# Encoder trunk on one core: a quartered first weight unit with x loaded first, the last down weights split by output half, the test for a second round moved behind the last weight splits, and a fourth place for split weights

**Profiler page.** How to read it: one execution, slowest core, us unless ns; L and a number is a source line. 1 busy time by engine, 2 the same in 40 slices (tenths; PEclk the granted TensorE clock), 3 DMA queues, 4 the chain that set the end, 5 groups by cost and what they waited for, 6 DMA issues and landing times.

```text
span 1477.3 us, 18462 instructions
## 1 busy us (share of the span) xinstructions
PE 1452.9 (98%) x6628; PEld 1201.6 (81%) x6628; DVE 1155.9 (78%) x888; ACT 965.4 (65%) x768; POOL 8.8 (1%) x20
## 2 busy tenths in 40 slices
PE   8999999999999999999999999999999999999997
PEld 7888788887888888888888888888888888887885
DVE  5647655457657888988988888898898898887887
ACT  5444544446355677777777777777777777776775
POOL 1000000000000000000000000000000000000000
PEclk9999999999999999999999999999999999999999
DMA  9644655555445399999999999999999999998993
GB/s 380 223 171 142 226 179 193 183 187 199 155 171 181 139 368 368 371 372 375 362 356 363 372 368 359 374 372 355 369 368 370 360 377 353 368 370 327 351 366 128
DMA packets 62334, 442.04 MB, mean 299 GB/s; under 512 B 7040, under 2 KB 7040, under 8 KB 9424
## 3 DMA queue, kind: packets, MB, share of 16 engines
q1 hardware_dynamic: 60624, 435.87, 78.7%
q0 software_dynamic: 1664, 5.55, 1.1%
HBM read 440.35 MB, written 1.05 MB: 299 GB/s over the span
## 4 chain that ended last, share of the span: by engine, by line
PE 94%; DVE 2%; ACT 2%; issue 1%; DMA 1%; SPq 0%; DVEq 0%; ACTq 0%
PE bank L1193 30%; PE bank L1195 29%; PE bank L1194 29%; PE bank L1491 2%; DVE w_lo L707 1%; DMA x_res<-x 1%; ACT w_hi L367 1%; PE bank L1201 0%; PE bank L1300 0%; PE bank L1289 0%; PE bank L1527 0%; PE bank L1529 0%; PE bank L1391 0%; ACT hT_hi L378 0%; PE bank L1309 0%
## 5 line engine op out<-in xcount | busy, mean ns | idle before, releaser
L707 DVE TENSOR_TENSOR w_lo<-raw,w_hi 128x2048 fp32r<-128x2048 f32 x413 | 940.1, 2289 | 240.2 <-ACT w_hi L367 239.1
L367 ACT ACTIVATE w_hi<-raw 128x2048 fp32r<-128x2048 f32 x413 | 790.3, 1916 | 215.3 <-PE bank L1195 210.7
L1193 PE MATMUL bank<-w_hi,hT_hi 128*128 128x512 f32 x1360 | 539.9, 397 | 7.5 <-DVE w_lo L707 3.4
L1195 PE MATMUL bank<-w_hi,hT_lo 128*128 128x512 f32 x1360 | 531.5, 391 | 0.0
L1194 PE MATMUL bank<-w_lo,hT_hi 128*128 128x512 f32 x1360 | 530.7, 390 | 0.0
L1193 PEld LDWEIGHTS bank<-w_hi,hT_hi 128*128 128x128 f32 x1360 | 256.1, 188 | 62.3 <-issue 4.6
L1195 PEld LDWEIGHTS bank<-w_hi,hT_lo 128*128 128x128 f32 x1360 | 255.8, 188 | 54.5
L1194 PEld LDWEIGHTS bank<-w_lo,hT_hi 128*128 128x128 f32 x1360 | 256.4, 189 | 50.9
L1193 PE MATMUL bank<-w_hi,gT_hi 128*128 128x512 f32 x536 | 210.0, 392 | 0.0
L1195 PE MATMUL bank<-w_hi,gT_lo 128*128 128x512 f32 x536 | 208.8, 390 | 0.0
L1194 PE MATMUL bank<-w_lo,gT_hi 128*128 128x512 f32 x536 | 208.6, 389 | 0.0
(11 more groups left out here) (164 smaller groups left out, 586.0 us busy)
## 6 DMA issues: line engine op xcount, KB each, us to landing
raw<-units_b SPq DMA_DIRECT2D x336, 1024.0 KB, 7.1
raw<-units_a SPq DMA_DIRECT2D x77, 1024.0 KB, 4.8
gain_post<-gains POOLq DMA_DIRECT2D x4, 512.0 KB, 4.1
gain_pre<-gains POOLq DMA_DIRECT2D x3, 512.0 KB, 4.9
x_res<-x SPq DMA_DIRECT2D x2, 512.0 KB, 8.9
gain_pre<-ln_gb POOLq DMA_DIRECT2D x2, 512.0 KB, 6.7
out<-x_res SPq DMA_DIRECT2D x4, 256.0 KB, 2.6
ws<-w_spatial POOLq DMA_DIRECT2D x2, 256.0 KB, 7.6
```

Of the source, the lines that this page charges most:

```text
L367: nc.scalar.activation(w_hi[:, like % SPLIT, :], raw[:, like % RAW, :], ACT.Copy).then_inc(hi_ready, 1)
L707: nc.vector.tensor_tensor(w_lo[:, like % SPLIT, :], raw[:, like % RAW, :], w_hi[:, like % SPLIT, :].bitcast(F32), ALU.subtract).then_inc(l ...
L1193: nc.tensor.matmul(dst, xh, wh, start=start, stop=False)
L1195: return nc.tensor.matmul(dst, xl, wh, start=False, stop=stop)
```

**Old kernel.**

| what | value |
|---|---|
| time, median of 3 runs | 1479.39 us |
| the profiled execution's own time | 1479.08 us |
| its span in the trace | 1477.3 us |
| TensorE products, busy | 1452.9 us, 98% |
| VectorE busy | 1155.9 us, 78% |
| ScalarE busy | 965.4 us, 65% |
| mean granted TensorE clock | 0.994 |
| DMA, mean over the span | 299 GB/s |
| VectorE split of one unit, mean | 2.289 us, 413 times |
| ScalarE split of one unit, mean | 1.916 us, 413 times |
| one product of 128 x 512 in the chain that ended last | 0.23 us |
| ScalarE square of one bank, from one to the next at the end | 0.78 us |

**Task.**

```python
def swiglu(h, w1, w3, w2):
    a = jnp.einsum('...d,df->...f', h, w1)
    b = jnp.einsum('...d,df->...f', h, w3)
    return jnp.einsum('...f,fd->...d', jax.nn.silu(a) * b, w2)
...
    out = jnp.zeros_like(t)
    for e in range(N_EXPERTS):
        out = out + gate[:, e:e + 1] * swiglu(t, w1[e], w3[e], w2[e])
...
    for l in range(DEPTH):
        h = rms_norm(x, pre_mix_g[l])
        y = token_mixer(h, w_in[l], w_fourier[l], w_gmlp[l], w_out[l], w_spatial[l], b_spatial[l],
                        gmlp_ln_g[l], gmlp_ln_b[l])
        x = x + rms_norm(y, post_mix_g[l])
        h = rms_norm(x, pre_ffn_g[l])
        y = swiglu(...) if l % 2 == 0 else moe_swiglu(...)
        x = x + rms_norm(y, post_ffn_g[l])
```

**Change tried.**

- x is loaded first, each half with a semaphore of its own; the identity comes between, the other constants after the fourth unit. The first unit comes in four quarters, each split and multiplied by itself. The first gain comes as one row and is spread over the partitions by a product with a row of ones. TensorE runs blank products before that. The other early loads of GpSimd's queue wait for x. The squares of x move behind the first splits.
- ScalarE and VectorE read the flag for a second round behind the whole last expert's splits, and no longer ahead of it.
- The last two down units are cut by output half instead of by rows, so that the first half of the output is complete one unit earlier; its eviction, its giving back and its squares come ahead of those of the second half.
- In the last expert the split weights have four places: the two token tiles `tok_hi` and `tok_lo` are the fourth.

```diff
@@ -38,6 +38,8 @@
 DENSE_AT = MIX_UNITS
 MOE_AT = 2 * MIX_UNITS + DENSE_UNITS
 ROUND_UNITS = NE * EXPERT_UNITS
+END_UNIT = MOE_AT + ROUND_UNITS
+FOUR_AT = END_UNIT - EXPERT_UNITS + LEAD + 2
 assert EXPERT_UNITS % RAW == 0 and RAW % SPLIT == 0 and ROUND_UNITS % RAW == 0
 F32 = mybir.dt.float32
...
@@ -267,6 +276,19 @@
         POS = (0, 2, 1, 3)
         TOKEN_ORDER = (0, 2, 1, 3)
+        def home(like):
+            if FOUR_AT <= like < END_UNIT:
+                k = (like - FOUR_AT) % (SPLIT + 1)
+                if k == 0:
+                    return tok_hi[:, :], tok_lo[:, :]
+                like = FOUR_AT + k - 1
+            return w_hi[:, like % SPLIT, :], w_lo[:, like % SPLIT, :]
+        def look_back(like):
+            return SPLIT + 1 if FOUR_AT <= like < END_UNIT else SPLIT
         def quarter(tensor, q):
             return tensor[:, q % 2, (q // 2) * CW:(q // 2 + 1) * CW]
...
@@ -291,14 +313,19 @@
             def load(slot, source):
                 sp.dma_start(raw[:, slot, :], source).then_inc(unit_landed[slot], 16)
-            sp.dma_start(cst[:, C_ID:C_ALL], consts[:, C_ID:C_ALL]).then_inc(cst_loaded, 16)
-            for u in range(RAW):
+            for t in range(NT):
+                sp.dma_start(x_res[:, t, :], x[t * P:(t + 1) * P, :]).then_inc(x_loaded[t], 16)
+                if t == 0:
+                    sp.dma_start(cst[:, C_ID:C_IOTA], consts[:, C_ID:C_IOTA]).then_inc(ident_loaded, 16)
+            for i in range(4):
+                cols = slice(i * CW, (i + 1) * CW)
+                sp.dma_start(raw[:, 0, cols], units_a[0][:, cols])\
+                    .then_inc(first_landed[i] if i < 3 else unit_landed[0], 16)
+            for u in range(1, RAW):
                 load(u, units_a[u])
-                if u == 0:
-                    for t in range(NT):
-                        sp.dma_start(x_res[:, t, :], x[t * P:(t + 1) * P, :]).then_inc(x_loaded, 16)
                 if u == 3:
                     sp.dma_start(cst[:, 0:C_ID], consts[:, 0:C_ID]).then_inc(dft_loaded, 16)
+                    sp.dma_start(cst[:, C_IOTA:C_ALL], consts[:, C_IOTA:C_ALL]).then_inc(cst_loaded, 16)
             for first, count, source in ((RAW, MOE_AT - RAW, units_a[RAW:MOE_AT]), (MOE_AT, ROUND_UNITS, units_b)):
                 turns = count // RAW
                 with sp.Fori(0, turns) as i:
...
@@ -329,7 +356,10 @@
             def vector(dst, src, semaphore):
                 pool.dma_start(dst, src.partition_broadcast(P)).then_inc(semaphore, 16)
-            vector(gain_pre[:, :], gains[0:1, :], pre_loaded)
+            pool.dma_start(gain_pre[0:1, :], gains[0:1, :]).then_inc(pre_loaded, 16)
+            nc.gpsimd.memset(zbuf[0:1, 0, 0, 0:P], 1.0).then_inc(ones_ok, 1)
+            for t in range(NT):
+                pool.wait_ge(x_loaded[t], 16)
             pool.dma_start(ws[:, :, :], w_spatial[0]).then_inc(ws_loaded, 16)
             pool.dma_start(bs[:, :, :], b_spatial).then_inc(small_loaded, 16)
             pool.dma_start(rw[:, :, :], router_w).then_inc(small_loaded, 16)
...
@@ -363,8 +393,8 @@
                 like = u if like is None else like
                 act.wait_ge(unit_landed[like % RAW], turns * 16 + 16 * (like // RAW + 1))
                 if not isinstance(u, int) or u >= SPLIT:
-                    act.wait_ge(unit_used, u - SPLIT + 1)
-                nc.scalar.activation(w_hi[:, like % SPLIT, :], raw[:, like % RAW, :], ACT.Copy).then_inc(hi_ready, 1)
+                    act.wait_ge(unit_used, u - look_back(like) + 1)
+                nc.scalar.activation(home(like)[0], raw[:, like % RAW, :], ACT.Copy).then_inc(hi_ready, 1)
             def square(source, n, i, q):
...
@@ -406,7 +436,7 @@
             def root_out(k, t):
-                act.wait_ge(sq_done, 4 * (2 * k + 1) + 2 * t + 2)
+                act.wait_ge(sq_done, 4 * (2 * k + 1) + (2 * t + 2 if k < 3 else t + 3))
                 nc.scalar.activation(tot[:, t:t + 1], sq[:, t:t + 1], ACT.Identity, bias=sq[:, t + 2:t + 3])\
                     .then_inc(tot_ok, 1)
                 act.wait_ge(tot_ok, NT * k + t + 1)
...
@@ -543,6 +573,29 @@
                     hi(u + i)
                 turned(n * GX)
+            def out_of(h):
+                nc.scalar.activation(yh[:, 4 * h:4 * h + 4, :], in_four(bank[2 + h][:, :]), ACT.Copy, scale=gs[:, 0:1])\
+                    .then_inc(y_h, 1)
+            def finish(turns, end):
+                act.wait_ge(gs_ok, turns * NE + NE)
+                act.wait_ge(unit_used, turns * ROUND_UNITS + (END_UNIT - 1))
+                out_of(0)
+                for q in range(2 if end else 0):
+                    square_back(turns, q)
+                act.wait_ge(unit_used, turns * ROUND_UNITS + END_UNIT)
+                out_of(1)
+                if end:
+                    for q in range(2, 4):
+                        square_back(turns, q)
+                        root_out(3, q - 2)
+            def square_back(turns, q):
+                act.wait_ge(back_ps, turns * (4 * NE) + (4 * (NE - 1) + q + 1))
+                square(bank[4 + q][:, :], 7, q, q)
             def expert(r, e0, i, last, stride=1):
...
@@ -588,14 +635,8 @@
                             if not last or j < GX - 2:
                                 turned(q + (j + 1))
                 if last:
+                    turned(q + (GX - 1), gTy_hi)
                     fetch(ACT.Sqrt)
-                    act.wait_ge(gs_ok, n + 1)
-                    for h in range(2):
-                        if h == 0:
-                            act.wait_ge(out_ps, i + 8)
-                        else:
-                            act.wait_ge(unit_used, at(EXPERT_UNITS - LEAD))
-                        out_of(h)
             def moe_round(r):
                 lead_in(r)
...
@@ -606,16 +647,26 @@
             def last_expert(turns):
                 expert(0, NE - 1, turns, True, NE)
-            hi(0)
-            act.wait_ge(x_loaded, 16 * NT)
+            def first_part(i):
+                cols = slice(i * CW, (i + 1) * CW)
+                act.wait_ge(first_landed[i] if i < 3 else unit_landed[0], 16)
+                nc.scalar.activation(w_hi[:, 0, cols], raw[:, 0, cols], ACT.Copy)\
+                    .then_inc(first_hi if i < 3 else hi_ready, 1)
+            evict_hT(0, Z[0], 0, 0)
+            first_part(0)
+            evict_hT(0, Z[0], 1, 1)
+            for i in range(1, 4):
+                first_part(i)
+            evict_hT(0, Z[0], 2, 2)
+            evict_hT(0, Z[0], 3, 3)
+            hi(1)
+            act.wait_ge(ident_loaded, 16)
+            fetch(ACT.Sqrt)
             square_of_x(0, 0)
-            for q in range(4):
-                evict_hT(0, Z[0], q, q)
             square_of_x(0, 1)
-            for u in range(1, SPLIT):
-                hi(u)
-            act.wait_ge(cst_loaded, 16)
             root_of_x(0)
+            hi(2)
             fetch(ACT.Gelu)
             nc.scalar.activation(ident_r[:, :], ident, ACT.Copy).then_inc(id_ok, 1)
             mixer(0)
...
@@ -676,18 +727,14 @@
             nc.scalar.activation(junk[:, 0:1], ident[:, 0:1], ACT.Silu)
             pack()
             moe_round(0)
+            last_expert(0)
             act.wait_ge(route_ok, 1)
             more = act.value_load(again[0:1, 0:1], min_val=0, max_val=1)
             with act.If(more > 0):
-                last_expert(0)
+                finish(0, False)
                 moe_round(1)
-            last_expert(more)
-            for q in range(4):
-                act.wait_ge(back_ps, more * 4 + (q + 1))
-                square(bank[4 + q][:, :], 7, q, q)
-            for t in range(NT):
-                root_out(3, t)
+                last_expert(1)
+            finish(more, True)
         @block.vector
...
@@ -993,6 +1040,27 @@
                         gated_hid(n * GX, u + 3)
                 turned(n * GX)
+            def out_of(n, h):
+                dve.wait_ge(y_h, n * 2 + (h + 1))
+                nc.vector.scalar_tensor_tensor(yl[:, 4 * h:4 * h + 4, :], in_four(bank[2 + h][:, :]), gs[:, 0:1],
+                                               yh[:, 4 * h:4 * h + 4, :].bitcast(F32), ALU.mult, ALU.subtract)\
+                    .then_inc(y_l, 1)
+            def times_last(q):
+                dve.wait_ge(sq_done, 4 * 7 + q + 1)
+                nc.vector.tensor_tensor(quarter(y_post, q), bank[4 + q][:, :],
+                                        gain_post[:, (q // 2) * CW:(q // 2 + 1) * CW], ALU.mult).then_inc(post_ok, 1)
+            def finish(turns, end):
+                out_of(turns * NE + (NE - 1), 0)
+                if end:
+                    dve.wait_ge(post_loaded, 16 * 4)
+                    times_last(0)
+                    times_last(1)
+                out_of(turns * NE + (NE - 1), 1)
             def expert(r, e0, i, last, stride=1):
...
@@ -1128,22 +1188,30 @@
                 dve.wait_ge(starts_ok, 2)
                 dve.wait_ge(pad_ok, 1)
+            def first_part(i):
```

(149 more changed lines are left out.)

**Predicted.** TensorE was taken to bound the kernel, so a change pays only where it stands idle: 1479.4 - 4.3 (beginning) - 3.4 (test) + 1.6 (end) = 1473.3 us, 8 times in 10 between 1470.2 and 1477.2 us.

**Effect.** Run time stayed within half a per cent, down by 0.4%.

The changed kernel takes 1474.68 us (median of 7 runs, 1470.38 to 1475.93); the kernel before, in the same session, 1478.44 us (7 runs, 1476.66 to 1481.66). The two medians differ by 3.8 us. The ratio is 0.996, with a 95% interval of 0.9949 to 0.9972, which is a gain of 4.1 to 7.5 us. The changed kernel's times lie in two groups, three at 1470.4 to 1471.5 us and four at 1474.7 to 1475.9 us; its median is the lowest of the upper group. The forecast was 1473.3 us, with a range of 1470.2 to 1477.2 us.

A forecast was written before the change was run, and what follows sets the result against it.

The forecast's parts named there:

- 4.3 us gained at the beginning: Kernel start: with x loaded first, first products at about 10 us, second unit's at about 16; 4.3 us gained.
- 3.4 us gained at the test ahead of the last expert: Before the last expert: TensorE misses its weights for 3.36 us; without the test there, 3.4 us come back whole.
- 1.6 us lost at the end: Kernel end: giving-back products and squares ahead of the last half's eviction put the norm 1.4 to 2.0 us later.
- ScalarE's idle 4.13 us: Before the last expert: ScalarE idles 4.13 us at the test, and TensorE then misses its weights for 3.36 us.
- the strongest way to the other side: Beginning: low clock, first 48 products 10.9 us more; end: test's 4.1 us open; near 1488 us; chance of slower 0.03.
- the wait of the second eviction for the two squares: Kernel end: ScalarE squares two quarters, 0.78 us each, before it can evict the last half.
- the fourth place makes the test fit into the slack at the end: Last expert: a fourth place lets both splitters finish a unit sooner, so the test fits mostly into the end's slack.

**Why the prediction was right in its total and wrong in its parts.**

The forecast was 1473.3 us from three terms: 4.3 us gained at the beginning, 3.4 us gained at the test ahead of the last expert, 1.6 us lost at the end. The kernel takes 1474.68 us against 1478.44 us; by the two profiled spans it gained 4.80 us, where 6.1 us were forecast. All three signs held, no size did, and one term was missing. That the total came out within 1.4 us of the forecast is luck, as the errors nearly cancel.

**The main cause of the gain is the test.** ScalarE and VectorE branched on the flag for a second round ahead of the last expert. That held up the split weights for 3.36 us of TensorE's time, and the idle time then brought the granted clock to 0.50 until 1366.9 us. The step "without the test there, 3.4 us come back whole" was mis-sized: between the first gate scales and the last product with weights the kernel gained 6.4 us, the four giving-back products that moved in there left out. With the test moved alone, in the kernel before, it gained 6.37 us there and the whole kernel went from 1478.95 to 1475.10 us; with the test alone put back in the changed kernel 1474.68 us became 1477.46 us, and the stretch was 6.8 us longer. With the test left in place and the wait filled by blank products the clock stayed full and 2.74 us came back there. I had read the wait and not the clock of the stretch behind it.

The forecast also saw the test in ScalarE's idle 4.13 us. What ended last was VectorE: 5.31 us from its branch to its next instruction, and ScalarE's part of the weights had then been there for 0.9 us. VectorE had read the flag before the round, so on VectorE it is the branch that costs, and not the reading. The loop over the experts ahead of it waits on counts held in registers too, and VectorE's longest wait in it is 1.7 us.

The Trainium skill, page "TensorE: Matmul & The Clock Gate", section "Part 1: The HAM clock gate", says that the throttled state is the default and that activity releases it, and that the clock gate's own records know half and full only. The traces agree: cut finely, the stretches are at 1.00 or at 0.50, and the values between them are those of stretches that hold a change. The Trainium skill, page "Runtime: NRT & Kernel Launch", section "Instruction fetch mechanics", says that a taken branch whose target lies outside the loaded pages makes the engine stall until a DMA has brought the target page. The traces agree: three packets of instructions, 0.02 MB, move during VectorE's 5.31 us and none in the 13 us before, and in the changed kernel three move where the test now stands. How ScalarE's 4.13 us part into the branch and the reading of the flag, which stand together there, no run shows.

The times give the test less than the traces do: 3.9 us by the medians where it was moved alone, 4.3 us by the ratios where it was put back. The mean granted clock of each execution says where to look. The 6.8 us of half clock behind the wait are 0.0023 of the mean, but with the test moved alone the mean rose only from 0.9936 (25 executions) to 0.9941 (10). So on average some 5 us of half clock came in elsewhere. At the 2.7 us that 6.8 us of it cost, that is about 2 us, most of the remainder (an estimate). Where they lay isn't recorded; in the profile it was the route.

**The beginning: 2.27 us and not 4.3 us.** By the times it is 2.2 us: with the old beginning alone put back the ratio to the kernel before went from 0.996 to 0.9975, with intervals that overlap. I had x's products with the gain at 6 to 8.7 us; they ran from 7.59 us, as the gain products ended only near 7.5 us (5.21 us + 2.34 us). The first product with weights came at 11.42 us (forecast 10), and the second unit's at 18.52 us (forecast 16). Of these 2.5 us 1.4 us are the later start. The other 1.1 us are the wait for the unit, which landed only at 14.2 us; I had taken for granted that it would be there. With the other early loads held back until it had landed, it was there by 12.9 us and its products came at 17.43 us, straight behind the first unit's. A stretch of half clock from 9.4 to 12.8 us, behind the products of a single row, cost about 0.6 us in the products with weights, of which only three fell into it. The forecast had named, as the strongest way to the other side, a low clock that would cost the first 48 products 10.9 us; it was there in kind, and not in size. It doesn't come each time: with four more blank products in the route, and the same beginning, the clock stayed full, and x's products with the gain began at 9.03 us.

**The end: 1.0 us and not 1.6 us.** The mechanism held. The four giving-back products of the first output half put 0.9 us ahead of the last product with weights, and the norm starts 5.63 us after it, not 5.50 us. The oversized term was the wait of the second eviction for the two squares: it started 0.66 us after the last product's start (1460.48 us) where it had been 0.43 us. What the squares save on one side, the chain gives back on the other: before, they ran while VectorE and TensorE worked on the second half, and cost nothing. The forecast's statement that the fourth place makes the test fit into the slack at the end was not needed: with three places the test was hidden as well.

**What was missing: the route.** The forecast had no term for the stretch in which the experts are chosen. In the profiles it took 27.98 us after and 25.27 us before, since the half clock held for 13.7 us and not 6.8 us. That is 2.71 us, more than the beginning gained. It doesn't need the change: the test moved alone, whose program is the old one up to there, took 27.93 us, and the changed kernel with its other early loads held back 25.49 us. That it is a draw of each execution is argued and not shown, as no kernel was profiled twice.

It would account for part of the two groups of the changed kernel's times. The four executions at 1474.7 to 1475.9 us have a mean granted clock of 0.991 or 0.992, the three at 1470.4 to 1471.5 us one of 0.993 or 0.994, and 6.8 us more of half clock would lower the mean by 0.0023. But the groups lie 4.4 us apart by their means, and the longer stretch costs 2.7 us, so something else parts them too. The Trainium skill, page "TensorE: Matmul & The Clock Gate", section "Part 1: The HAM clock gate", says that the activity monitor runs freely and doesn't start anew with a kernel, so that the same kernel shows more or fewer slow products from run to run. The traces fit: three kernels whose program is the same up to the end of the route held the half clock in it for 6.8, 6.8 and 13.7 us.

So the total came out near because the test's clock (3.0 us too low), the end (0.6 us too pessimistic), the beginning (2.0 us too high) and the route (2.7 us not foreseen) nearly cancel: 6.1 + 3.0 + 0.6 - 2.0 - 2.7 is 5.0 us. The last stores, 0.13 us longer, and the rounding make it the 4.80 us of the spans.

**What to carry to other kernels.**

Price an idle time of TensorE by the stretch behind it as well: look at the granted clock until it is full again, for here a wait of 3.36 us cost 6.4 us by the traces, and filling it brought 2.7 us back. Put runtime branches where the engine that reads them has slack; behind the last splits it cost nothing that the trace shows, ahead of them it cost those 6.4 us. Before you credit or blame a change with 2 to 3 us in a 1475 us kernel, compare the stretches that it doesn't touch, and the mean granted clock of the executions.

**What the runs showed of the hardware.**

- The granted clock fell about 2 us into an idle time, with no product issued, and was full again only 5.6 us after dense products had resumed (1361.34 to about 1366.9 us). Ten blank products of 128 x 128, which filled 2.4 us of the 3.6 us, kept it full; 1.22 us idle were left.
- In the route TensorE is busy by the records for 1.3 to 2.0 us of each 2 us, with products of 8 columns, blank products and transposes among the others, and the clock falls all the same, for 6.8 or for 13.7 us in seven of eight profiles.
- A branch over a long body kept VectorE 5.31 and 5.72 us from its next instruction, with three packets of instructions moved meanwhile each time; the reading of a flag and the same branch left ScalarE idle for 4.13 and 4.35 us.
- Ten float32 products of 128 x 128 stand as 20 records and took 2.39 us at full clock, 0.24 us each; I had counted 0.33 us, the busy time of two records.
